# Rotary pairs laid 32 rows apart, key sums by column groups, and two output tiles in another buffer

**Profiler page.** How to read it: one execution, slowest core, us unless ns; L and a number is a source line. 1 busy time by engine, 2 the same in 40 slices (tenths; PEclk the granted TensorE clock), 3 DMA queues, 4 the chain that set the end, 5 groups by cost and what they waited for, 6 DMA issues and landing times.

```text
span 562.8 us, 7205 instructions; the slowest of 8 cores (556.4 to 562.8 us)
## 1 busy us (share of the span) xinstructions
PE 338.1 (60%) x2642; PEld 201.3 (36%) x2642; DVE 173.4 (31%) x296; ACT 86.4 (15%) x186; POOL 207.9 (37%) x149
## 2 busy tenths in 40 slices
PE   2799998869999998985556000000000665666594
PEld 2777767649889874841002000000000000000120
DVE  0900511140322742101000787777675000000101
ACT  2623234223323322100011000000001000000001
POOL 0874656506214640000000168989474332310000
PEclk9899999998999998997675555555555655555586
DMA  7999999999979979999999999999999999999994
GB/s 228 349 332 345 340 337 308 329 333 342 342 242 323 342 251 295 342 342 344 342 350 318 336 346 342 346 335 331 323 345 334 345 341 348 317 340 338 338 339 172
DMA packets 27348, 182.82 MB, mean 325 GB/s; under 512 B 3313, under 2 KB 3857, under 8 KB 6321
## 3 DMA queue, kind: packets, MB, share of 16 engines
q1 hardware_dynamic: 17810, 114.97, 60.7%
q0 software_dynamic: 9216, 67.11, 35.1%
q10 hardware_dynamic: 288, 0.27, 0.2%
HBM read 182.09 MB, written 0.26 MB: 324 GB/s over the span
## 4 chain that ended last, share of the span: by engine, by line
DMA 49%; PE 29%; DVE 7%; issue 5%; POOL 5%; ACT 2%; SPq 1%; DVEq 0%; POOLq 0%; ACTq 0%
DMA later<-in_v,expert_index 15%; DMA later<-in_u,expert_index 10%; DMA ring<-in_w_query 9%; DMA ring<-in_w_k 8%; PE bank L1005 5%; DMA later<-in_w_proj 5%; PE bank L948 3%; PE bank L944 3%; PE bank L885 3%; PE bank L945 3%; PE bank L1029 3%; POOL later L370 2%; DMA ring<-in_w_ki 1%; POOL stage L370 1%; DVE later L847 1%
## 5 line engine op out<-in xcount | busy, mean ns | idle before, releaser
L1176 PE MATMUL bank<-later,work 128*32 128x512 f32 x160 | 37.3, 1027 | 148.6 <-DVE work L852 127.2
L393 POOL TENSOR_TENSOR w_lo<-ring,w_hi 128x512 fp32r<-128x512 f32 (+1 forms) x68 | 87.7, 1310 | 80.3 <-ACT w_hi L427 79.1
L885 PE MATMUL bank<-ring,own_t 128*32 128x512 f32 x448 | 64.8, 697 | 19.2 <-DMA ring<-in_w_query 15.3
L944 PE MATMUL bank<-x_hi,w_hi 128*128 128x256 f32 x256 | 66.3, 291 | 8.4 <-ACT w_hi L427 8.4
L1176 PEld LDWEIGHTS bank<-later,work 128*32 128x32 f32 x160 | 4.8, 140 | 179.7 <-issue 179.7
L370 POOL DMA_INDIRECT later<-in_u,expert_index x20 | 40.2, 2012 | 76.1 <-DVE expert_index L836 64.0
L945 PE MATMUL bank<-x_lo,w_hi 128*128 128x256 f32 x256 | 64.8, 285 | 0.0
L944 PEld LDWEIGHTS bank<-x_hi,w_hi 128*128 128x128 f32 x256 | 49.4, 193 | 11.2 <-issue 11.0
L427 ACT ACTIVATE w_hi<-ring 128x512 fp32r<-128x512 f32 (+1 forms) x68 | 38.5, 611 | 90.3 <-DMA ring<-in_w_k 59.8
L847 DVE SCALAR_TENSOR_TENSOR later<-later,work 128x2048 f32<-128x2048 f32 x20 | 45.8, 2292 | 14.4 <-DMA later<-in_u,expert_index 14.2
L945 PEld LDWEIGHTS bank<-x_lo,w_hi 128*128 128x128 f32 x256 | 49.5, 193 | 0.1
(11 more groups left out here) (205 smaller groups left out, 346.0 us busy)
## 6 DMA issues: line engine op xcount, KB each, us to landing
ring<-in_w_k SPq DMA_DIRECT2D x16, 1024.0 KB, 22.8
ring<-in_w_q SPq DMA_DIRECT2D x16, 1024.0 KB, 24.2
ring<-in_w_query SPq DMA_DIRECT2D x16, 1024.0 KB, 26.9
ring<-in_w_out SPq DMA_DIRECT2D x15, 1024.0 KB, 19.0
ring<-in_w_v SPq DMA_DIRECT2D x10, 1024.0 KB, 21.8
ring<-in_w_gate SPq DMA_DIRECT2D x9, 1024.0 KB, 28.7
ring<-in_w_idx SPq DMA_DIRECT2D x16, 520.0 KB, 16.9
later<-in_w_v SPq DMA_DIRECT2D x5, 1024.0 KB, 13.8
```

The lines of the kernel that those rows point to most:

```text
L393: nc.gpsimd.tensor_tensor(WL[:, u, 0:n], w, WH[:, u, 0:n].bitcast(F32), ALU.subtract).then_inc(lo_ready, 1)
L885: ins = mm(blocks(bank, b), lhsT, w[:, BW * b:BW * (b + 1)], start=first, stop=last)
L944: mm(dst, WH[:, u, c], XH[:, k, :], start=k == 0, stop=False)
L1176: ins = mm(blocks(PEERBANK, b), DG[:, g, :], PICKED[pick_slot(n)][:, BW * b:BW * (b + 1)], start=g == 0, stop=g == PICKS - 1)
```

**Starting point.**

- median of three runs: 567.95 us (564.72 to 575.39)
- profiled execution: 564.43 us; span 562.8 us on the slowest core
- spans of the cores: 556.4 to 562.8 us
- granted TensorE clock, mean: 0.739 to 0.760
- TensorE, weight loads: 60%, 36% busy
- GpSimd, VectorE, ScalarE: 37%, 31%, 15% busy
- from HBM: 182.09 MB, 324 GB/s over the span
- chain that ended last: DMA 49%, TensorE 29%, VectorE 7%, issue 5%, GpSimd 5%, ScalarE 2%

**Task.**

```python
hn = rms_norm(h, norm_mix)
qa, ka, va, qb, kb, vb, qi, ki, wi = split(hn @ w_in)      # 2048 -> 7248
qa, ka = rms_norm(qa), rms_norm(ka)                         # 8 heads of 128
out_a = chunked_relpos_attention(qa, ka, va, rel_bias)      # softmax over admissible chunks
qb = partial_rope(rms_norm(qb), positions)                  # first 32 of 128 columns turn
kb = partial_rope(rms_norm(kb), positions)
qi = partial_rope(qi, positions)                            # first 16 of 64 columns turn
ki = partial_rope(ki, positions)
out_b = dsa_attention(qb, kb, vb, qi, ki, wi)               # indexer picks the top 64 keys
h = h + concat(out_a, out_b) @ w_out
h = h + peer_ffn(rms_norm(h))                               # 8 heads x 16 of 16384 experts
h = h + sigmoid(rms_norm(h) @ ple_gate) * (p @ ple_proj)

def partial_rope(x, pos):                                   # half = 16 (heads) or 8 (indexer)
    x1, x2 = x[..., :half], x[..., half:rot]
    return concat([x1 * cos - x2 * sin, x2 * cos + x1 * sin, x[..., rot:]])
```

**Patch.** The host reorders the columns of the heads' and the indexer's weights so that the two halves of a rotary pair lie 32 rows apart in the transposed tiles. VectorE then reads one half's rows and writes the other's, with the sign in the sine table, and TensorE's permutation products go. The sums of squares of four key heads are made at once by a 32-column block of ones, straight in the layout of the scores; the mean, with an epsilon table made once, is taken for all four heads in one operation, ScalarE takes the square root and VectorE the reciprocal with one Newton step. GpSimd's power and the spreading and transposing of the scales go. Output tiles 6 and 7 load into the two halves of the yt buffer once value tile 7 is used, so the ring carries two tiles fewer. The constants shrink from 500 to 307 columns.

```diff
 NEG = -1.0e30
 TAKEN = -3.0e38
 ROT, IROT = HD // 4, IDIM // 4
+QUAD = 32
+ROPED = 2 * QUAD
+POS_ROWS = QUAD + ROT // 2
...
-BESIDE = [("v", t) for t in (12, 13, 10, 14, 11, 15)] + [("out", 8)] + LATE
+OUT_IN_YT = [("out", 6), ("out", 7)]
+BESIDE = [("v", t) for t in (12, 13, 10, 14, 11, 15)] + [("out", 8)] + OUT_IN_YT + LATE
 IN_RING = [tile for tile in TILES if tile not in BESIDE]
...
-for _name, _w in (("ident", P), ("sum4", P), ("fold", Q), ("perm", P), ("iperm", IDIM), ("freq", 1), ("ifreq", 1),
-                  ("rank", PK), ("ones", 1), ("mhalf", 1)):
+for _name, _w in (("ident", P), ("sum4", P), ("fold", Q), ("freq", 1), ("ifreq", 1),
+                  ("rank", PK), ("mhalf", 1)):
...
-    areas = [cut(stage, 2 * D, D)] + [cut(later, j * D, D) for j in range(6)] + [cut(ytreg, j * D, D) for j in range(2)]
+    areas = [cut(stage, 2 * D, D)] + [cut(later, j * D, D) for j in range(6)] + [cut(ytreg, j * D, D) for j in (0, 1, 0, 1)]
...
-    SQK = cut(work, 2048, 2, T)
-    RKX = cut(work, 2560, 2, 8, Q)
+    SQK = cut(work, 2048, 4, T)
...
+                if (kind, k) == OUT_IN_YT[0]:
+
+                    sp.wait_ge(tile_used, used(("v", 7)))
...
-            def key_norms(grp):
-                inv_sqrt(KSCALE[:, grp, :], KSCALE[:, grp, :], (vark_ready, grp + 1), rk_ready)
-
             for h in SPLIT:
-                if h == 9:
-                    key_norms(1)
-
                 for u in range(PARTS):
...
-                if h >= 2:
-                    act.wait_ge(ssk_mm, h - 1)
+                if h >= 4:
+                    act.wait_ge(ssk_mm, h // 4)
 
                 nc.scalar.activation(KT[:, h, :], ps[h % 2][:, 0:T], ACT.Copy, scale=GKA if h < 8 else GKB).then_inc(k_evac, 1)
-                nc.scalar.activation(SQK[:, h % 2, :], ps[h % 2][:, 0:T], ACT.Square).then_inc(sqk_ready, 1)
-
-            def key_scales(m, bank):
-                act.wait_ge(rkb_mm, m + 1)
-                if m == 1:
-                    act.wait_ge(s_ready, 2)
-                nc.scalar.activation(RKB.rearrange("p a b -> p (a b)"), ps[bank][:, :], ACT.Copy).then_inc(rkb_ready, 1)
+                nc.scalar.activation(SQK[:, h % 4, :], ps[h % 2][:, 0:T], ACT.Square).then_inc(sqk_ready, 1)
+
+            def key_roots(g):
+                act.wait_ge(vark_ready, g + 1)
+                nc.scalar.activation(RKB[:, g % 2, :], S[:, g % 2, :], ACT.Sqrt).then_inc(root_ready, 1)
 
             def softmax_exp(g):
                 act.wait_ge(s_ready, g + 1)
...
             key_squares(8)
-            key_scales(0, 2)
+            key_roots(0)
+            key_roots(1)
             key_squares(9)
...
             key_squares(14)
+            key_roots(2)
             key_squares(15)
-            key_scales(1, 4)
+            key_roots(3)
             softmax_exp(2)
...
+            nc.vector.tensor_copy(RSPREAD, EPSX.unsqueeze(2).broadcast_to([P, TT, P])).then_inc(epsx_spread, 1)
...
             def key_variance(grp):
-                dve.wait_ge(ssk_mm, 4 * grp + 4)
-                nc.vector.scalar_tensor_tensor(out=KSCALE[:, grp, :].rearrange("p (k i) -> p k i", k=TT),
-                                               in0=ps[SSBANK][:, 8 * grp:8 * grp + 8].rearrange("p (k i) -> p k i", k=TT),
-                                               scalar=1.0 / HD, in1=EPSX.unsqueeze(2).broadcast_to([P, TT, 4]),
-                                               op0=ALU.mult, op1=ALU.add).then_inc(vark_ready, 1)
-
-            def key_spread(grp):
-                dve.wait_ge(rk_ready, grp + 1)
-                if grp == 2:
-                    dve.wait_ge(rkb_ready, 1)
-                nc.vector.tensor_copy(RKX[:, grp % 2, :, :], KSCALE[:, grp, :].unsqueeze(2).broadcast_to([P, 8, Q])).then_inc(rkx_ready, 1)
+                dve.wait_ge(ssk_mm, grp + 1)
+                nc.vector.scalar_tensor_tensor(out=S[:, grp % 2, :], in0=ps[SSBANK][:, (grp % 2) * T:(grp % 2 + 1) * T],
+                                               scalar=1.0 / HD, in1=EPSB[:, :], op0=ALU.mult, op1=ALU.add).then_inc(vark_ready, 1)
+
+            def key_scales(grp):
+                dve.wait_ge(root_ready, grp + 1)
+                var, scale, err = S[:, grp % 2, :], RKB[:, grp % 2, :], TMP[:, 0, :]
+                seq(nc.vector.reciprocal(scale, scale))
+                seq(nc.vector.tensor_tensor(err, scale, scale, ALU.mult))
+                seq(nc.vector.scalar_tensor_tensor(out=err, in0=err, scalar=-0.5, in1=var, op0=ALU.mult, op1=ALU.mult))
+                seq(nc.vector.scalar_tensor_tensor(out=scale, in0=err, scalar=1.5, in1=scale, op0=ALU.add, op1=ALU.mult))
+
+            first, second, both = slice(0, QUAD), slice(QUAD, ROPED), slice(0, ROPED)
+
+            def turn_pairs(tmp, v, sin):
+
+                own[0] += 2
+                nc.vector.tensor_tensor(tmp[first], v[second], sin[second], ALU.mult).then_inc(dve_own, 1)
+                nc.vector.tensor_tensor(tmp[second], v[first], sin[first], ALU.mult).then_inc(dve_own, 1)
 
             def key_rope(h):
-                dve.wait_ge(kperm_mm, h - 7)
                 dve.wait_ge(k_evac, h + 1)
                 tab = slice(TAB_K, TAB_K + T)
-                own[0] += 2
-                nc.vector.tensor_tensor(TMP[:, 0, :], ps[ROTBANK][:, 0:T], SIN[:, tab], ALU.mult).then_inc(dve_own, 1)
-                nc.vector.tensor_tensor(TMP[:, 1, :], KT[:, h, :], COS[:, tab], ALU.mult).then_inc(dve_own, 1)
-                dve.wait_ge(dve_own, own[0])
-                nc.vector.tensor_tensor(KT[:, h, :], TMP[:, 0, :], TMP[:, 1, :], ALU.add).then_inc(k_roped, 1)
+                turn_pairs(TMP[:, 0, :], KT[:, h, :], SIN[:, tab])
+                seq(nc.vector.tensor_tensor(TMP[both, 1, :], KT[both, h, :], COS[both, tab], ALU.mult))
+                nc.vector.tensor_tensor(KT[both, h, :], TMP[both, 0, :], TMP[both, 1, :], ALU.add).then_inc(k_roped, 1)
                 dve.wait_ge(k_roped, h - 7)
 
             lo = slice(0, IDIM)
 
             def own_tab(t):
-                return t[lo, TAB_IQ:TAB_IQ + Q].unsqueeze(1).broadcast_to([IDIM, KC, Q])
+                return t[:, TAB_IQ:TAB_IQ + Q].unsqueeze(1).broadcast_to([P, KC, Q])
 
             def by_q(v):
                 return v.rearrange("p (n q) -> p n q", q=Q)
 
             def indexer_keys_rope():
-                dve.wait_ge(ki_perm, 1)
+                dve.wait_ge(idx_evac, 2)
                 tab = slice(TAB_IK, TAB_IK + T)
-                seq(nc.vector.tensor_tensor(ITMP[lo, 0:T], ps[4][lo, T:2 * T], SIN[lo, tab], ALU.mult))
-                dve.wait_ge(idx_evac, 2)
+                turn_pairs(ITMP[:, 0:T], KISB, SIN[:, tab])
+                dve.wait_ge(dve_own, own[0])
                 seq(nc.vector.tensor_tensor(KIT[lo, :], KISB[lo, :], COS[lo, tab], ALU.mult))
                 nc.vector.tensor_tensor(KIT[lo, :], KIT[lo, :], ITMP[lo, 0:T], ALU.add).then_inc(ki_roped, 1)
                 dve.wait_ge(ki_roped, 1)
 
             def indexer_queries_rope():
-                dve.wait_ge(qi_perm, 1)
-                seq(nc.vector.tensor_tensor(by_q(ITMP[lo, :]), by_q(ps[3][lo, :]), own_tab(SIN), ALU.mult))
-                seq(nc.vector.tensor_tensor(by_q(QIT[lo, :]), by_q(QIT[lo, :]), own_tab(COS), ALU.mult))
+                dve.wait_ge(qir_ready, 1)
+                turn_pairs(by_q(ITMP), by_q(QIT), own_tab(SIN))
+                dve.wait_ge(dve_own, own[0])
+                seq(nc.vector.tensor_tensor(by_q(QIT[lo, :]), by_q(QIT[lo, :]), own_tab(COS)[lo], ALU.mult))
                 nc.vector.tensor_tensor(QIT[lo, :], QIT[lo, :], ITMP[lo, :], ALU.add).then_inc(qi_roped, 1)
...
+            dve.wait_ge(epsb_mm, 1)
+            seq(nc.vector.tensor_copy(EPSB[:, :], ps[4][:, 0:T]))
             key_variance(0)
...
-            key_spread(0)
-            key_spread(1)
             dve.wait_ge(trig_ready, 2)
-            dve.wait_ge(qperm_mm, 1)
-            dve.wait_ge(q_gained, 2)
             roped = QT[:, :, 2 * Q:4 * Q].rearrange("p i (b q) -> p i b q", q=Q)
             own_cos, own_sin = (t[:, TAB_Q:TAB_Q + Q].unsqueeze(1).unsqueeze(1).broadcast_to([P, 4, 2, Q]) for t in (COS, SIN))
             qtmp = TMP[:, 0, :].rearrange("p (i b q) -> p i b q", i=4, q=Q)
-            seq(nc.vector.tensor_tensor(qtmp, ps[2][:, 0:T].rearrange("p (i b q) -> p i b q", i=4, q=Q), own_sin, ALU.mult))
-            seq(nc.vector.tensor_tensor(roped, roped, own_cos, ALU.mult))
-            nc.vector.tensor_tensor(roped, roped, qtmp, ALU.add).then_inc(q_roped, 1)
+            dve.wait_ge(q_gained, 2)
+            turn_pairs(qtmp, roped, own_sin)
+            dve.wait_ge(dve_own, own[0])
+            seq(nc.vector.tensor_tensor(roped[both], roped[both], own_cos[both], ALU.mult))
+            nc.vector.tensor_tensor(roped[both], roped[both], qtmp[both], ALU.add).then_inc(q_roped, 1)
...
             def softmax_scores(g):
                 dve.wait_ge(s_mm, g // 2 + 1)
-                dve.wait_ge(rkb_ready, g // 2 + 1)
...
             for g in (0, 1):
```

(107 more changed lines are left out.)

**Estimate beforehand.** It took the weight traffic from HBM as the bound, so gains come only from DMA holes: TensorE's 5.9 us saving shrinks them by about 5.5 to 6 us, smaller constants save a few tenths, giving 562 us, between 557 and 567.

**Effect.** New time over old: 1.0098, so slower.

The changed kernel takes 570.38 us (median of 20 executions, 569.5 to 573.71); the kernel before takes 566.68 us (20 executions, 563.18 to 575.39). The ratio is 1.0098, 95% interval [1.0078, 1.0118]: slower by 1%. Ratios here leave disturbed executions out, medians do not. Of the 20 executions of the kernel before, 11 took 563.18 to 567.95 us and nine took 570.83 to 575.39 us; the clocks of their cores are not on record.

A forecast was written before the change was run, and what follows sets the result against it.

The forecast's parts named there:

- two holes in the weight traffic: DMA gaps at 160 to 165 and 203 to 209 us, with edges about 7.6 us, to shrink by about 5.5 to 6.
- the saved products: Removed from TensorE, 126 to 206 us: five key sums at 0.36 us, five key turns at about 0.6, indexer turns 0.6 and 1.0.
- its other side: Table loads or longer scales delay TensorE's second weighting, its clock falls, about 570 us; 3% chance of slower.
- TensorE's saving: Removed products less one added group sum of 0.5 us: 5.9 us between 126 and 206 us, about 2.5 before the first hole.
- VectorE has room: VectorE's fourth operation per key and four operations per group scale were to fit into its idle time.
- The part that was to do nothing: Moving output tiles 6 and 7, queued before the 10.7 us wait for the last key head, brings no bytes past it.

**Why the prediction was wrong.**

The prediction said 562 us, between 557 and 567, from 567.95 us: TensorE would save 5.9 us between 126 and 206 us, and two holes in the weight traffic would shrink by about as much. It came out at 570.38 us, 1% slower than before.

**The step that failed: the saved products were priced at a fixed clock.** The sum took the work away and kept TensorE at 1.00. With the change the granted clock of some pairs of cores falls to 0.81 at 118 to 136 us and does not come above that level until about 270 us. This is the main cause. It takes neighbouring cores together (0 and 1, 2 and 3, 4 and 5, 6 and 7), and a pair is called low here when its mean clock over the whole span is under 0.72; the others have about 0.75. In the changed kernel 51 of 80 pairs were low in one measurement and 14 of 32 in another, and no execution of 28 was free of one; the kernel before had 4 low pairs of 240 on three chips, in 3 of 60 executions. The time is that of the slowest core. Measured beside each other on one chip, pairs of the changed kernel that kept 1.00 took 557.05 us, low ones 566.7 us, pairs of the kernel before 560.4 us: against the kernel before, a kept pair gains 3.35 us and a low pair loses 6.3 us. Executions took 568.62 us against 563.35 us. On a low core the first weighting of the inputs takes 17.08 us instead of 14.01, the products of the last key head end at 211.6 us instead of 204.9 (means over eight cores), and the DMA time lost from 140 to 240 us is 12.2 us instead of 5.6, as the loads that reuse the split buffers wait for that key head.

The starting figure was off too. It was the median of three executions (564.72, 567.95, 575.39 us). Of 20 executions beside the changed kernel's first measurement nine took 570.83 to 575.39 us and 11 at most 567.95 us; no clocks are on record for them, so whether the kernel before had low pairs on that chip more often than the 3 of 60 is not known. On the other chips it took 563.16 to 563.35 us.

The prediction named a fallen clock and 570 us as its other side, with 3% for slower, but as the result of a late second weighting of the inputs at 220 us. That 570 us came out is luck: the fall that costs the time comes 100 us earlier, while TensorE is busy, and to another level. The late weighting came true as well, and cost nothing, as told below.

**What brings the clock down.** Not the turns: with the rotary part alone the kernel took 561.92 us (ratio 0.998) with 1 low pair of 40. The key sums do: that part alone gave 8 of 20 on the same chip. In it the products taken from TensorE decide: the changed kernel with every removed product given back, unused, had 1 low pair of 40 there (563.73 us, ratio 1.0009), though VectorE and ScalarE did all their new work and GpSimd stayed relieved of its power. Which of the products count is less sharp. On a second chip the changed kernel had 14 low pairs of 32, with the one-column sums alone back 9 of 48, with the permutation-sized products alone back 8 of 20. With the one-column sums and the scale-sized transposes back it had 3 of 40, on a third chip where the changed kernel was not run. So it is shown that the removed products together kept the clock up, and the runs point to the light ones among them. Waits in place of products did not protect: 10 of 16, though there a single wait of 8.1 us stood ahead of the place where the clock falls. Why products do and waits don't is not settled, nor is whether VectorE has a part beside them. With its new work cut out 9 of 40 were low, on a chip where the changed kernel was not run.

The Trainium skill, page "TensorE: Matmul & The Clock Gate", in "Part 1: The HAM clock gate", describes a peak-current limit that holds TensorE at 13/16 of 2.4 GHz once a third core of a die runs dense products, and says that it takes the whole die. The level agrees with the 0.81 of the traces. The extent does not: here neighbouring pairs change alone, as when cores 4 and 5 kept 1.00 while 6 and 7 were low, and the kernel before runs its all-core products at 1.00 in 57 of the 60 executions with recorded clocks. That it is this limit which acted here is not shown.

**Terms that were mis-sized: TensorE's saving and the holes.** TensorE's saving was summed from the removed products, 5.9 us with the group sum counted against it. At a clock of 1.00 TensorE took 79.7 us before, from its first product after the last index tile to the end of the last key head (mean of eight cores), and 77.9 us with the change (the eight cores that kept 1.00 in two executions): 1.9 us saved. With all products given back it took 81.0 us (on another chip), so they are worth about 3 us there, where the sum had 1.8 + 3.0 + 0.6 + 1.0 = 6.4. Part of the rest is wait that the removed products had filled. The ends of the stretch and its waits on core 4 before:

```profile
126.34 0.45 PE L925 MATMUL bank<-x_hi,w_hi 128*64 128x256 f32 x1 [1.57 <-ACT w_hi L427]
...
159.79 3.70 PE L1029 MATMUL bank<-ring,yt 128*32 128x128 f32 x128 [0.24 <-DVE yt L761]
...
205.56 0.64 PE L948 MATMUL bank<-x_hi,w_lo 128*128 128x256 f32 x4
```

and with the change, where the first weighting and the values after it wait longer:

```profile
124.32 0.45 PE L928 MATMUL bank<-x_hi,w_hi 128*64 128x256 f32 x1 [1.03 <-ACT w_hi L423]
...
141.59 14.05 PE L1001 MATMUL bank<-work,stage 128*128 128x256 f32 x64 [0.76 <-ACT work L454]
...
156.88 3.70 PE L1025 MATMUL bank<-ring,yt 128*32 128x128 f32 x128 [1.24 <-DVE yt L763]
...
201.04 0.64 PE L951 MATMUL bank<-x_hi,w_lo 128*128 128x256 f32 x4
```

The holes were read from one core, the slowest, and taken for all. They cost 7.5 us there and 5.6 us on the mean of the eight cores. The first was deepest on core 4 and missing on three cores: core 3 had a DMA share of 1.01 from 140 to 190 us, and the mean loss in that stretch is 0.8 us before and 0.8 us on the cores that kept 1.00 with the change. The second shrank as forecast, but from 4.8 to 2.9 us. The gain in span was forecast as 5.5 to 6 us plus a few tenths and measured 3.35 us.

**A step that failed without cost: VectorE has room.** VectorE was to do its four operations per key and per scale in idle time. Its idle time is gone between the top-k and the second softmax, 194 to 216 us. Timeline of VectorE, core 4 at clock 1.00 (start, duration, operation):

```profile
209.03 1.75 DVE L650 RECIPROCAL work<-work 128x256 f32<-128x256 f32 x1 [0.17 <-DVE stage L668]
...
212.54 0.42 DVE L748 SCALAR_TENSOR_TENSOR work<-bank,work 128x256 f32<-128x256 f32 x1 [0.17 <-DVE work L653]
```

And TensorE on the same core, waiting for the last turn before the second scores:

```profile
209.00 1.07 PE L979 MATMUL bank<-stage,work 128*32 128x256 f32 x16 [2.96 <-DVE stage L668]
```

The last key head ends 2.4 us earlier on cores at 1.00 (202.4 us instead of 204.9, means over eight cores), but the second softmax begins at 213.3 us where it began at 212.8, and the second weighting of the inputs at 220.5 where it began at 218.9. Between 208 and 222 us the clock falls to 0.50 on each of these eight cores, where it did on four of eight before. So this side of the prediction, a late weighting and a fallen clock, did come about. It cost nothing that the spans show: with the turns cut to one operation and the reciprocals and Newton steps left out the second weighting began at 214.7 us, and pairs at 1.00 took 557.1 us, the same. It stands ahead of DMA traffic that is full again from 210 us on.

**The part that was to do nothing: output tiles 6 and 7 in the yt buffer.** The queue's wait for the last key head was to stay. It grew instead, from 10.7 us to 17.1 us on a core at 1.00 and 19.0 us on one at 0.81, because the queue comes to it sooner. The two tiles bring no bytes past that wait, as was said: the kernel with this part in place and all products back took 563.73 us against 563.31 us. This part was not run by itself.

**What to carry to other kernels.**

Products removed from TensorE may not be worth their time when eight cores run dense products: look at the granted clock of every core before and after, not only of the slowest, and count over several executions. If cores fall into two kinds by neighbouring pairs, the slowest core's profile alone shows a kernel that lost on all fronts, and the pairs that kept their clock show what the edit itself is worth (here 3.35 us). Read a hole in the traffic on every core before counting it in a sum: the slowest core's can be its own. Before an edit that empties TensorE's stream of light products, plan a version with part of them kept, and measure both.

**What the runs showed of the hardware that was not expected.**

- The granted clock has a level of 0.81 beside 0.50 and 1.00. It is taken by pairs of neighbouring cores: all 28 executions of the changed kernel had such a pair, and 3 of 60 of the kernel before.
- One-column products with a full 128x128 weight load, 0.36 us a head, go with a lower share of low pairs (9 of 48 beside 14 of 32), and with eight more products of 128 columns it is 3 of 40, on another chip; idle waits of TensorE gave 10 of 16.
- VectorE's reciprocal of 128x256 float32 takes 1.75 us, four times the 0.42 us of a product of that size.
- A VectorE operation of 32x256 with both inputs in SBUF takes 0.41 us, and 1.39 us at 194.09 us on core 4, where GpSimd was inside 8.49 us of unbroken subtraction. The Trainium skill, page "SBUF — State Buffer", in "SBUF: two separate sides", says that a VectorE instruction with two SBUF inputs contends with a GpSimd instruction that reads SBUF; the two durations agree with it:

```profile
194.09 1.39 DVE L660 TENSOR_TENSOR work<-stage,sin 32x256 f32<-32x256 f32 x1 [0.17 <-DVE bias L712]
...
199.06 0.41 DVE L660 TENSOR_TENSOR work<-stage,sin 32x256 f32<-32x256 f32 x1 [0.17 <-DVE stage L668]
```
